# The last wait put on the operation itself, on ScalarE and VectorE

**Profiler page.** The page is one execution under the profiler, slowest core; times in us unless marked ns, Lnnn a source line. Parts: engine busy times, 40 slices in busy tenths (PEclk is TensorE's granted clock), DMA queues, the critical chain, the costliest instruction groups (busy, mean ns, idle before and its releaser), DMA issues.

```text
span 2913.8 us, 63925 instructions; the slowest of 8 cores (2882.1 to 2913.8 us)
## 1 busy us (share of the span) xinstructions
PE 2313.9 (79%) x24096; PEld 1493.5 (51%) x24096; DVE 1459.5 (50%) x2866; ACT 1189.4 (41%) x2503; POOL 483.8 (17%) x912
## 2 busy tenths in 40 slices
PE   1666877777877799979996777787787779999998
PEld 0445655655655344534444655565565644454443
DVE  3387677587687432212124656667666642222222
ACT  1355556465565222212214646656556532122321
POOL 0410110101101122211231110110110202222200
PEclk9778988988988899989997988998988989999999
DMA  6964443444434566872594242342331445687521
GB/s 190 214 195 135 157 138 114 148 141 128 134 131 134 159 161 149 210 202 73 126 210 133 87 117 69 107 125 72 104 118 46 133 120 122 142 205 239 172 97 58
DMA packets 175323, 401.58 MB, mean 138 GB/s; under 512 B 18608, under 2 KB 79664, under 8 KB 175024
## 3 DMA queue, kind: packets, MB, share of 16 engines
q0 software_dynamic: 84960, 235.46, 32.2%
q1 hardware_dynamic: 88912, 157.83, 17.3%
q10 hardware_dynamic: 1152, 4.19, 0.4%
HBM read 355.47 MB, written 94.90 MB: 155 GB/s over the span
## 4 chain that ended last, share of the span: by engine, by line
PE 60%; DMA 12%; DVE 9%; issue 9%; ACT 8%; POOL 0%; DVEq 0%; SPq 0%; ACTq 0%; POOLq 0%
PE PS L825 21%; PE PS L476 11%; PE PS L844 6%; DMA wbf<-w_in_bf 4%; DMA w_in_bf<-wbf 4%; PE PS L804 3%; PE PS L867 3%; PE PS L465 2%; PE PS L626 2%; DMA BIG<-ada_w 1%; PE PS L636 1%; DVE BIG L1403 1%; ACT HBF L961 1%; DMA wbf<-w_in 1%; DMA XN<-xend 1%
## 5 line engine op out<-in xcount | busy, mean ns | idle before, releaser
L476 PE MATMUL PS<-HBF,wbf 128*128 128x256 bf16 x3456 | 452.3, 288 | 65.2 <-DMA wbf<-w_in_bf 31.3
L825 PE MATMUL PS<-BIG,wbf 128*128 128x512 bf16 x2112 | 468.8, 381 | 19.5 <-DVE BIG L1781 15.5
L1921 POOL DMA_DIRECT2D wbf<-w_in_bf x378 | 203.0, 537 | 1318.1 <-PE PS L476 1233.6
L476 PEld LDWEIGHTS PS<-HBF,wbf 128*128 128x128 bf16 x3456 | 340.3, 103 | 144.2 <-issue 80.6
L1781 DVE TENSOR_TENSOR BIG<-BIG,PS 128x512 bf16<-128x512 f32 x176 | 121.0, 688 | 543.6 <-PE PS L825 477.7
L825 PEld LDWEIGHTS PS<-BIG,wbf 128*128 128x128 bf16 x2112 | 204.2, 98 | 264.4 <-issue 25.8
L1289 ACT ACTIVATE BIG<-PS 128x512 f32<-128x512 f32 x176 | 105.1, 598 | 480.9 <-PE PS L825 480.8
L844 PE MATMUL PS<-BIG,wbf 128*128 128x512 bf16 x1056 | 236.9, 382 | 7.2 <-DMA wbf<-wd_bf 7.0
L825 PE MATMUL PS<-XN,wbf 128*128 128x512 bf16 x704 | 164.1, 387 | 28.4 <-DMA XN<-h 28.4
L844 PEld LDWEIGHTS PS<-BIG,wbf 128*128 128x128 bf16 x1056 | 103.3, 98 | 130.7 <-issue 14.1
L804 PE MATMUL PS<-YAB,WOUT 128*128 128x256 bf16 x640 | 101.8, 295 | 50.7 <-DVE XO L1770 37.7
(11 more groups left out here) (268 smaller groups left out, 4655.5 us busy)
## 6 DMA issues: line engine op xcount, KB each, us to landing
wbf<-w_in_bf POOLq DMA_DIRECT2D x378, 256.0 KB, 3.3
BIG<-ada_w SPq DMA_DIRECT2D x88, 512.0 KB, 4.3
xmid<-XO SPq DMA_DIRECT2D x16, 1024.0 KB, 6.2
wbf<-w_in POOLq DMA_DIRECT2D x54, 256.0 KB, 6.3
w_in_bf<-wbf POOLq DMA_DIRECT2D x54, 256.0 KB, 6.3
XN<-xend SPq DMA_DIRECT2D x12, 1024.0 KB, 7.0
wbf<-wg POOLq DMA_DIRECT2D x44, 256.0 KB, 4.9
wbf<-wu POOLq DMA_DIRECT2D x44, 256.0 KB, 5.5
```

The costliest lines, as they stand in the source:

```text
L476: last = pe.matmul(bk, WBF[n % NWB][:, k, :], HBF[:, k, :], start=k == 0, stop=k == 7)
L825: last = pe.matmul(by256(pb(2 * g + v % 2)), WBF[n % NWB][:, k, :], (H2B if h else H2A[q % NQ])[:, :, k, :], start=k == 0, stop=k == 7)
L1921: pool.dma_start(out=slot(n), in_=src).then_inc(*ld_w[n % NWB].up(n))
```

**Starting point.**

| what | us |
|---|---|
| median of 3 runs | 2912.51 |
| lowest and highest | 2910.24, 2912.99 |
| profiled execution, its own time | 2915.54 |
| span of its slowest core (core 1) | 2913.8 |
| TensorE matmuls busy in the span | 2313.9 |
| VectorE busy in the span | 1459.5 |
| ScalarE busy in the span | 1189.4 |

**Task.**

```python
for l in range(DEPTH):
    mod = (cs @ ada_w[l] + ada_b[l])[:, None, :]
    sh1, sc1, g1, sh2, sc2, g2 = jnp.split(mod, 6, axis=-1)
    h = rmsnorm(x, norm1_g[l]) * (1.0 + sc1) + sh1
    p = h @ w_in[l]                                   # 1024 -> 3456
    pa_x, pa_y, pb_q, pb_f, pb_v, pb_g, pc = jnp.split(p, offsets, axis=-1)
    ya = rglru_mixer(pa_x, pa_y, ...)                 # linear recurrence
    yb = hgrn2_mixer(pb_q, pb_f, pb_v, pb_g, ...)     # chunks of 64
    yc = rwkv7_mixer(pc, ...)                         # delta rule, a 64x64 state per head
    y = jnp.concatenate([ya, yb, yc], axis=-1) * mix_beta[l]
    x = x + g1 * (y @ w_out[l])
    h = rmsnorm(x, norm2_g[l]) * (1.0 + sc2) + sh2
    x = x + g2 * (jax.nn.silu(h @ w_gate) * (h @ w_up)) @ w_down
return rmsnorm(x, final_g)
```

**Change tried.** The programs of ScalarE and VectorE get a wrapper around their engine. It holds back each wait until the next call: another wait or a DMA issue puts the held one out as an instruction, an operation takes it on itself. Thus of several waits ahead of an operation all but the last stay instructions. TensorE's program, and those of GpSimd and SyncE, are not wrapped.

```diff
+class Engine:
+    def __init__(self, e):
+        self.e, self.held = e, None
+
+    def wait_ge(self, sem, count):
+        self.flush()
+        self.held = sem, count
+
+    def flush(self):
+        if self.held:
+            self.e.wait_ge(*self.held)
+        self.held = None
+
+    def go(self, inst):
+        if self.held:
+            inst._wait_ge(*self.held)
+        self.held = None
+        return inst
+
+    def activation(self, *a, **k):
+        return self.go(self.e.activation(*a, **k))
...
+    def tensor_tensor(self, *a):
+        return self.go(self.e.tensor_tensor(*a))
...
+    def dma_start(self, **k):
+        self.flush()
+        return self.e.dma_start(**k)
...
     def scalar_program(act):
+        act = Engine(act)
         for l in range(L):
...
     def vector_program(dve):
+        dve = Engine(dve)
         for l in range(L):
```

More of the change, by code:

```diff
@@ L43, in of, with matmul, copy, memset @@
         return self.sem, (self.at[name] if self.known else self.step)
+class Engine:
[13 more added lines that the diff above has]
+        return inst
+    def matmul(self, *a, **k):
+        return self.go(self.e.matmul(*a, **k))
+    def activation(self, *a, **k):
+        return self.go(self.e.activation(*a, **k))
+    def copy(self, *a):
+        return self.go(self.e.copy(*a))
+    def memset(self, *a):
+        return self.go(self.e.memset(*a))
+    def tensor_copy(self, *a):
+        return self.go(self.e.tensor_copy(*a))
+    def tensor_tensor(self, *a):
+        return self.go(self.e.tensor_tensor(*a))
+    def tensor_scalar(self, *a):
+        return self.go(self.e.tensor_scalar(*a))
+    def scalar_tensor_tensor(self, *a, **k):
+        return self.go(self.e.scalar_tensor_tensor(*a, **k))
+    def tensor_tensor_scan(self, *a):
+        return self.go(self.e.tensor_tensor_scan(*a))
+    def dma_start(self, **k):
+        self.flush()
+        return self.e.dma_start(**k)
 def col_layout():
```

**After the run.** Run time went down by 1.1%.

| what | before | after |
|---|---|---|
| ratio of the times, with its 95% interval | 1 | 0.9892 (0.9846 to 0.9938) |
| median of all runs, us | 2911.38 | 2900.9 |
| span of the profiled execution, slowest core, us | 2913.8 | 2880.0 |
| TensorE matmuls busy, us | 2313.9 | 2293.6 |

The kernel became faster: 1.1% of some 2911 us are 31 us, by the interval 18 to 45 us. The median of 2900.9 us also holds executions in which one die ran at a lower granted clock; the ratio leaves them out, and the other two took 2873.6 and 2881.7 us.

The account below looks back on a forecast made before the run. The prediction took hand-overs into ScalarE and VectorE to bound the scan stretches, where TensorE is busiest but not full. About 400 hops at 0.04 us make 16 us; with some loss, a gain of 15 us: 2897 us, between 2876 and 2913 us.

Parts of the forecast that it names:

- the scan stretches: 165 to 950 and 1560 to 2350 us, both layers: TensorE isn't full there, so the gain was expected here.
- the feed-forward part: Stretches where TensorE is busy 258 of 260 us; they should gain nearly nothing.
- What a hop saves: Each hop into VectorE or ScalarE can save between 0.02 and 0.06 us; 0.04 us was taken.
- How many hops: 11 waits between 532 and 575 us, one in every 4 us; over 1575 us of scan stretches about 400 hops.
- the chain's 9% of issue time: Issue on the chain that ended last: much belongs to TensorE's own starts, which stay.
- How much of it arrives: Of the 16 us saved on hops in the scan stretches, a gain of 15 us was expected.
- What comes back as waiting for weights: Part of the saving on the hops returns as waiting for weights; no separate size given.
- Table loads under the wait: ScalarE's table loads, 1.28 us each, may hide under the held wait; most lie beside a full TensorE: at most some us.
- The way to the other side: An operation carrying its wait starts 0.02 us later on each of 400 hops, ending at 2921 us; slower had chance 0.08.

**Why the prediction was right in place and direction, and half too small in size.**

**What gave the gain.** The main cause is the hand-over: an operation that carries its last wait started 0.02 us after the product it waited for, where the wait as an instruction of its own made it 0.09 us. A kernel that had all 3967 wait instructions back, but ahead of the wait that matters, kept the gain (ratio 0.9886, 0.9822 to 0.9951); one that had them behind that wait took about 23 us more than the kernel before. The Trainium skill, page "Perfetto Trace Analysis", section "DVE / Act Engine Instruction", says that such an operation is pushed into a wait queue and leaves the sequencer free for the next one. The traces agree with it: with the wait on the operation no sequencer entry is left between product and operation, 0.02 us in all, and 3967 more instructions ahead of such operations cost nothing that could be measured.

**Where.** The forecast put the gain into the scan stretches, where TensorE waits for the other engines, and next to nothing into the feed-forward part. That held: cut at the same table loads, the scan stretches of the profiled core took 1510.8 us instead of 1545.3 us, and all the rest 1369.2 us instead of 1368.5 us. On the mean of the eight cores the scan stretches gave 32.4 us and the rest 7.0 us.

**The number that came out.** The forecast of 2897 us stands near the median of 2900.9 us by luck: its gain was 15 us, and the ratio gives 31 us (18 to 45 us).

**What a hop saves: too small.** This is the term that was mis-sized. A hop is the way from the end of an operation to the start of the one that waits for it. The prediction took 0.04 us as its saving, as the middle between the wait's own 0.02 us and the 0.06 us with the issue time behind it, and held that the 0.03 us ahead of the wait would stay. Nearly all of that went too: 0.07 us of 0.09 us.

**How many hops: nearly right.** It counted 11 waits of the two engines in the chain between 532 and 575 us and took that rate, one in 4 us, for 1575 us of scan stretches: 400. Counted over the whole of those stretches (165 to 950 and 1560 to 2350 us) the chain of the kernel before holds 374 + 330 = 704 such waits. But the chain also follows a sequencer that has run ahead of its engine, and a wait passed there costs nothing. So it is here (the chain of the kernel before; then two operations of VectorE in its timeline):

```profile
582.97 0.14 DVE BIG L1723
583.11 0.12 issue
583.24 0.02 DVEq L1746
583.26 0.13 issue
583.39 0.02 DVEq L1402
583.41 1.27 issue
584.68 0.94 DVE BIG L1670
```

```profile
582.97 1.79 DVE L1723 TENSOR_TENSOR_SCAN BIG<-CST,EPS,BIG 128x768 f32<-128x768 f32 x1
584.68 0.93 DVE L1670 TENSOR_TENSOR BIG<-BIG 128x768 f32<-128x768 f32 x1
```

The operation of line 1723 runs until 584.76 us; both waits pass while it runs, and the chain books its time as issue. Of the 704 waits 278 passed so, with their own engine still at work. The other 426 found it idle and make 363 hops, 63 of them with two waits; on the other cores there are 363 to 376. The sum was thus 400 times 0.04, 16 us; by what was measured it is 363 times 0.07, 25 us.

**What the issue time was.** The prediction took much of the chain's 9% of issue time for TensorE's own starts, which would stay. They stayed, but were a fifth of it: 44 of the 220 us of issue that the chain holds in the scan stretches, 38 us after the change. The largest part, 140 us, is time in which VectorE or ScalarE was itself at work, as in the lines above. Only 30 us led to one of the two standing idle, and 13 us of these are left.

**How much of it arrives: nearly all, as idle time.** Of the 25 us, 22.0 us went out of TensorE's idle time in the scan stretches (mean of the eight cores, 395.0 to 373.0 us). With a met wait put behind every wait, 0.07 us more on every hop, this idle time rose by 22.2 us; with four behind TensorE's counts alone, and four behind the others alone, by 91.6 us together, four times as much. What the sum had no term for is the rest of the 39.4 us that the profiled executions lost on this mean: 10.4 us of TensorE's busy time in the scan stretches, and 7.0 us outside them.

**Whose waits.** The forecast spoke of hops into VectorE and ScalarE without telling apart whose count they wait for. TensorE's are 1791 of the 3967, and both kinds count: with only those put on the operation the ratio was 0.9896 (0.9847 to 0.9944), with only the others 0.9926 (0.9891 to 0.9961).

**What comes back as waiting for weights: nothing to see.** This was named as a loss. TensorE's waits for the projection weights in the kernel before (total us, times, longest):

```profile
PE PS L476 <- DMA wbf<-w_in_bf: 31.3, 13, 5.2
...
PE PS L476 <- DMA wbf<-w_in: 26.4, 18, 5.4
```

And in the changed kernel:

```profile
PE PS L530 <- DMA wbf<-w_in_bf: 28.3, 11, 5.6
PE PS L530 <- DMA wbf<-w_in: 28.3, 21, 5.8
```

57.7 us became 56.6 us.

**Table loads under the wait: only where the wait that matters is the last.** The prediction thought that ScalarE's table loads might hide under the held wait. Some do. At line 1255 the operation waits for TensorE alone; in the kernel before, its two table loads came after that wait:

```profile
L1255 ACT ACT_TABLE_LOAD x2 | 2.6, 1283 | 8.2 <-PE PS L786 8.2
```

In the changed kernel the load runs at once and the operation waits (start, length, engine, idle before and what ended it); at the first product of a feed-forward block the load still waits:

```profile
1148.99 1.28 ACT L72 ACT_TABLE_LOAD   x1
1153.10 0.90 ACT L72 ACTIVATE BIG<-PS,EPS 128x768 f32<-128x768 f32 x1 [2.82 <-PE PS L840]
...
1239.47 1.28 ACT L72 ACT_TABLE_LOAD   x1 [25.33 <-PE PS L879]
1240.76 0.60 ACT L72 ACTIVATE BIG<-PS 128x512 f32<-128x512 f32 x1
```

There two waits stand in front, TensorE's first, so it is the one that stays an instruction, ahead of the load. The nine loads at this place wait 92.1 us in total after the change and 83.1 us before it. The four loads that did move lie outside the scan stretches. There the profiled core gained nothing (1368.5 and 1369.2 us) and the mean of the eight cores 7.0 us; four times 1.28 us could be at most 5.1 us of that, and no run tells how much was.

**The way to the other side**, that an operation with its wait starts later than one that finds it met, didn't occur: the operations of neither engine take longer in sum (VectorE 1457.4 against 1459.5 us, ScalarE 1189.1 against 1189.4 us), and the hops are shorter.

**What stays open.** A third of what the scan stretches lost, 10.4 of 32.4 us on the mean of the eight cores (18.8 of 34.5 us on the profiled one), is TensorE's busy time, for example fp32 products of 425 ns instead of 468 ns. The granted clock of the eight cores was 0.920 instead of 0.915. Over the kernels of this case the two go together: 1123.5 us busy at 0.920, 1133.9 us at 0.915, and with lengthened hops 1158.4 and 1156.9 us at 0.902 and 0.901. It looks as if shorter idle gaps gave a little clock back, but no run held the clock fixed, so it isn't shown.
